# High and low rows side by side: the high weights' gate and up products in one pass of 512 columns

## The chip, the cores and the metric

The kernel runs on one core of a Trainium2 chip. The metric is the device time of one execution in microseconds (us). TensorE (PE) multiplies, ScalarE (ACT) and VectorE (DVE) work element by element, GpSimd (POOL) does small sums and gathers, SyncE (SP) issues most DMAs. "PEld" in the profile is TensorE's weight load, which runs beside its matmuls.

## The reference, cut to what matters

A block on 256 tokens of width 1024: a first layer (three mixers and an expert layer), then two layers with feed-forward stages, four in all (FFN0 to FFN3). The change touches only those:

```python
def swiglu(h, w_gate, w_up, w_down):          # D_MODEL 1024, D_FF 2816
    return (jax.nn.silu(h @ w_gate) * (h @ w_up)) @ w_down

# in second_block, for each of 2 layers, before and after its mixer:
f = swiglu(rms_norm_2(x, g[0]), w_ffn_gate[layer, 0], w_ffn_up[layer, 0], w_ffn_down[layer, 0])
x = x + 0.5 * rms_norm_2(f, g[1])
```

All is float32. The kernel gets that accuracy from reduced-precision matmuls (fp32r) by splitting each operand into a high part and the low rest, and adding three products: high x high, high x low, low x high.

## The kernel before, in words

**Panels.** Weights come in panels of 1 MB (128 partitions x 2048 words) through three slots. SP loads a panel into `raw`; ScalarE copies it to `hi` (L773), VectorE subtracts to get `lo` (L1359); TensorE uses both. Each engine follows one global order of panels, `PLAN` (L65 to L106), which also says which PSUM bank a panel's result goes to and how many evacuations it counts (`EVAC`). The semaphores are counters along this order: `lo_done` (panel split), `panel_used` (panel multiplied), `evacuated` (bank read out). A split of panel p waits until p-3 is used; a load waits until p-3 is split.

**Rows.** The normalized input lies transposed in `xh` and `xl` (L204, L205): 8 blocks k of 128 features, each with 256 token columns. Before the change they are two buffers.

**A feed-forward stage** (`ffn`, four copies of it: SP L527, ACT L1106, DVE L1913, PE L2597) has 11 steps of 256 inner features. Step 0 is the first pair (`first_pair`, L2569): its gate is a panel, its up weights lie in a spare buffer, both are multiplied token by token, and the product is turned by TensorE into bank 3. Steps 1 to 10 are alike. TensorE runs gate i and up i (`panel_a`: for each of two halves f of 128 features and each k three matmuls `exact3`, the weights stationary, 256 token columns moving, into one PSUM bank per panel: gate in bank 0, up in bank 1), then down i-1 (`down`: 24 matmuls of 512 columns into ACC). ScalarE applies silu to the gate's bank (L1113), VectorE multiplies with up's bank (L1922, result `ff_a`), ScalarE copies the high part `ah` (L1118), VectorE subtracts the low part `al` (L1927) and counts `ff_lo`. Down i-1 waits for `ff_lo` of step i-1, a whole gate and up after these were made.

**The end of an FFN.** After up 10, TensorE runs the first token tile of down 9 (12 matmuls), then waits for `ff_lo` of step 10 (L2641), whose parts are `fh` and `fl` in `oh` and `ol`, then down 10 and the rest. FFN0 to FFN2 also split a spare panel for the stage that follows (`split_spare`, ACT L1100, DVE L1872): on VectorE it stands ahead of the last product in program order. After an FFN comes `post` (norms, residual sum, transposes).

**Order.** Each engine's program is written out by hand, and each runs in order.

The line of all matmuls in the profile is L2144 (helper `mm`).

Of the kernel before, what the change touches and what calls it, by code (L numbers as in the profile page):

```python
# [20 lines left out]
F32, F32R = mybir.dt.float32, mybir.dt.float32r  # L21
# [5 lines left out]
P = 128  # L27
# [37 lines left out]
def plan_panels():  # L65

    plan = []

    def add(name, count, pieces=1, words=PANEL, banks=(0, 1), spare=0):
        for j in range(count):  # L70
            b = banks[j % len(banks)] if banks else None
            plan.append((name, pieces, words, b, (b is not None) + spare))

    add("sb", 6)
    add("nsa_q", 2, pieces=4)
    add("nsa_kv", 3)
    add("nsa_gate", 1, words=KD * N_GATES, banks=(1,))
    add("hg", 8, banks=(1,))
    for _ in range(3):
        add("merge", 4, banks=(1, 0))  # L80
        add("branch", 2, pieces=2, banks=())
    add("w_out", 4, banks=())
    add("peer_q", 3, banks=())
    add("peer_q", 1, pieces=0, banks=())

    def ffn(name):
        add(name, 1, spare=1)
        for _ in range(1, FF_STEPS):
            add(name, 2)
            add(name, 1, banks=())  # L90
        add(name, 1, banks=())

    ffn("ffn0")
    add("conv_in", 1, spare=1)
    add("conv_in", 1, banks=(2,))
    add("conv_in", 9, banks=(0, 1, 2))
    add("conv_out", 4, banks=())
    ffn("ffn1")
    add("kv", 1, spare=1)
    add("kv", 4)  # L100
    ffn("ffn2")
    add("q", 1, spare=1)
    add("q", 4)
    add("o", 4, banks=())
    ffn("ffn3")
    return plan  # L106
# [75 lines left out]
def build(nc, io):  # L182
    ctx = ExitStack()
    with ctx:
        place = {}

        def sb(name, shape, dt=F32):
            place[name] = -(-nc.sbuf_base // 32) * 32
            return ctx.enter_context(nc.sbuf_tensor(name, shape, dt))

        def over(name, shape, at, skip=0, dt=F32):

            return nc.alloc_sbuf_tensor_at(name, shape, dt, offset=place[at] + skip)

        def sem(name):
            return ctx.enter_context(nc.semaphore(name))
# [4 lines left out]
        lo = [sb(f"lo{s}", [P, PANEL], F32R) for s in range(SLOTS)]  # L201
        x = sb("x", [P, TT, D])
        xn = sb("xn", [P, TT, D])
        xh = sb("xh", [P, KD, T], F32R)  # L204
        xl = sb("xl", [P, KD, T], F32R)  # L205
        oh = sb("oh", [P, 3, PAIRS, T], F32R)
        ol = sb("ol", [P, 3, PAIRS, T], F32R)
        ah = sb("ah", [P, 2, T], F32R)
# [85 lines left out]
        rows = [over(f"rows{j}", [P, ROW], "oh", 4 * ROW * j)[:, :] for j in range(3)]  # L294
        rows += home[1:4]
        rows += [over(f"rows_{w}{s}", [P, ROW], f"{w}{s}")[:, :] for w in ("hi", "lo") for s in late]
        rows += [over(f"rows_{w}", [P, ROW], w)[:, :] for w in ("xh", "xl")]
        rows += [raw[late[1]][:, :], home[4], home[5], home[0]]
        EARLY = 12
        assert late[1] == FIRST["peer_q"] % SLOTS  # L300
# [26 lines left out]
        carve(2 * PANEL)  # L327
        ff_at = top[0]
        ff_s, ff_a = carve(2, T), carve(2, T)
        sq_dump = carve(4, 512, at=ff_at)  # L330
        causal = carve(len(BLOCKS), P)
        df_mx, df_sum, df_r = carve(4, TT), carve(4, TT), carve(4, TT)
# [22 lines left out]
        def bank(b):  # L355
            return PS[:, b, :] if b < 4 else ACC[:, b - 4, :]
# [62 lines left out]
        u_used, v_used, diag_ready = sem("u_used"), sem("v_used"), sem("diag_ready")  # L419
        best_ready, exp_done, gelu_done, act_ready = sem("best_ready"), sem("exp_done"), sem("gelu_done"), sem("act_ready")  # L420
        ff_hi, ff_lo = sem("ff_hi"), sem("ff_lo")
        cv_pad, cv_chain, cv_y, cv_hi, cv_lo = sem("cv_pad"), sem("cv_chain"), sem("cv_y"), sem("cv_hi"), sem("cv_lo")
        lam_loaded, lam_dots, lam_exped = sem("lam_loaded"), sem("lam_dots"), sem("lam_exped")
        df_staged, df_scored, df_chain, df_max = sem("df_staged"), sem("df_scored"), sem("df_chain"), sem("df_max")
# [4 lines left out]
        def wait(eng, s, value):  # L429

            if not isinstance(value, int) or value > 0:
                eng.wait_ge(s, value)

        def along(table, p, m=0, i=0):

            return table[p] + i * (table[p + m] - table[p]) if m else table[p]
# [330 lines left out]
        def _(act):  # L767
# [338 lines left out]
            def ffn(f, following=None):  # L1106
                p0 = FIRST[f"ffn{f}"]
                last = p0 + 3 * FF_STEPS - 2

                def silu(p, m=0, r=0):  # L1110
                    act.wait_ge(panel_used, p + m * r + 1)
                    act.wait_ge(evacuated, along(EVAC, p, m, r))
                    nc.scalar.activation(ff_s.rearrange("p f t -> p (f t)"), bank(BANK[p]), ACT.Silu).then_inc(evacuated, 1)  # L1113

                def upper(p, down_done, m=0, r=0, out=ah[:, :, :]):
                    act.wait_ge(evacuated, along(EVAC, p, m, r) + 2)
                    act.wait_ge(panel_used, down_done)
                    nc.scalar.activation(out, ff_a, ACT.Copy).then_inc(ff_hi, 1)  # L1118

                split(p0 + 1)  # L1120
                silu(p0)
                split(p0 + 2)

                act.wait_ge(ff_turned, f + 1)
                nc.scalar.activation(ah.rearrange("p f t -> p (f t)"), bank(3), ACT.Copy).then_inc(ff_hi, 1)

                with act.Fori(1, FF_STEPS - 1) as i:
                    split(p0 + 3, 3, i - 1)
                    split(p0 + 4, 3, i - 1)
                    silu(p0 + 1, 3, i - 1)  # L1130
                    split(p0 + 5, 3, i - 1)
                    upper(p0 + 1, p0 + 4 + 3 * (i - 1), 3, i - 1)

                i = FF_STEPS - 1
                split(p0 + 3, 3, i - 1)
                split(p0 + 4, 3, i - 1)
                if following is not None:
                    split_spare(following)
                silu(p0 + 1, 3, i - 1)
                upper(p0 + 1, p0, 3, i - 1, fh)  # L1140
                if last + 1 < NP:
                    split(last + 1)

# [201 lines left out]
        def _(dve):  # L1345
# [567 lines left out]
            def ffn(f, following=None):  # L1913
                p0 = FIRST[f"ffn{f}"]
                last = p0 + 3 * FF_STEPS - 2

                def product(p, i, m=0, r=0):

                    dve.wait_ge(evacuated, along(EVAC, p, m, r))
                    dve.wait_ge(panel_used, p + m * r + 1)  # L1920
                    wait(dve, ff_lo, FF_STEPS * f + i)
                    v.tensor_tensor(ff_a.rearrange("p f t -> p (f t)"), ff_s.rearrange("p f t -> p (f t)"), bank(BANK[p]), ALU.mult)\  # L1922
                        .then_inc(evacuated, 1)

                def rest(i, up=ah[:, :, :], out=al[:, :, :]):
                    dve.wait_ge(ff_hi, FF_STEPS * f + i + 1)
                    v.tensor_tensor(out, ff_a, up.bitcast(F32), ALU.subtract).then_inc(ff_lo, 1)  # L1927

                split(p0 + 1)
                dve.wait_ge(evacuated, EVAC[p0] + 1)  # L1930
                dve.wait_ge(spare_used, SPARE[f"ffn{f}"] + 1)
                v.tensor_tensor(ff_a.rearrange("p f t -> p (f t)"), ff_s.rearrange("p f t -> p (f t)"), bank(1), ALU.mult).then_inc(evacuated, 1)
                split(p0 + 2)

                dve.wait_ge(ff_hi, FF_STEPS * f + 1)
                v.tensor_tensor(al.rearrange("p f t -> p (f t)"), bank(3), ah.bitcast(F32).rearrange("p f t -> p (f t)"), ALU.subtract).then_inc(ff_lo, 1)

                with dve.Fori(1, FF_STEPS - 1) as i:
                    split(p0 + 3, 3, i - 1)
                    split(p0 + 4, 3, i - 1)  # L1940
                    product(p0 + 2, i, 3, i - 1)
                    split(p0 + 5, 3, i - 1)
                    rest(i)
                i = FF_STEPS - 1
                split(p0 + 3, 3, i - 1)
                split(p0 + 4, 3, i - 1)
                if following is not None:
                    split_spare(following)
                product(p0 + 2, i, 3, i - 1)
                rest(i, fh, fl)  # L1950
                if last + 1 < NP:
                    split(last + 1)
# [189 lines left out]
        def _(pe):  # L2142
# [454 lines left out]
            def ffn(f, stream):  # L2597
# [11 lines left out]
                def down(p, i, m=0, r=0, first=False):  # L2609
# [5 lines left out]
                            last = down_part(p, t, half, first=first)  # L2615
                    last.then_inc(panel_used, 1)

                first_pair(f"ffn{f}", stream)
                panel_a(p0 + 1)
                pe.wait_ge(evacuated, EVAC[p0] + 2)  # L2620
                rows = ff_a.rearrange("p f t -> p (f t)")
                for j in range(2):
                    for t in range(TT):
                        last = nc.tensor.transpose(bank(3)[:, j * T + t * P:j * T + (t + 1) * P],
                                                   rows[:, t * PC + j * P:t * PC + (j + 1) * P], ident[:, :])
                last.then_inc(ff_turned, 1)
                panel_a(p0 + 2)
                down(p0 + 3, 0, first=True)
                with pe.Fori(2, FF_STEPS - 1) as i:
                    panel_a(p0 + 1, 3, i - 1)  # L2630
                    panel_a(p0 + 2, 3, i - 1)
                    down(p0 + 3, i - 1, 3, i - 1)
                p = p0 + 3 * FF_STEPS - 5
                panel_a(p)
                panel_a(p + 1)
                begin(p + 2)
                pe.wait_ge(ff_lo, FF_STEPS * (f + 1) - 1)
                for half in range(2):
# [136 lines left out]
```

## Time and profile before

| | before |
|---|---|
| runs, median (lowest to highest) | 2068.1 us (2067.37 to 2069.46), 3 runs |
| profiled execution | 2067.32 us |
| its span | 2065.6 us |
| mean granted TensorE clock | 0.954 |
| TensorE busy | 1880.1 us, 91% |
| VectorE / ScalarE / GpSimd busy | 1283.1 / 779.2 / 417.8 us |
| instructions | 30992 |

The span runs from the first to the last instruction; the execution's time has 1.7 us around it. A busy TensorE is not TensorE at its peak: the end of a matmul is modelled, so times from start to start say what one costs.

### The profile page before, as it was taken

The numbers are of one execution on the slowest core, as the hardware profiler recorded it, in microseconds if no ns is written. First come the engines' busy times: TensorE is split into PE (matmuls) and PEld (weight loads), VectorE is DVE, ScalarE is ACT, GpSimd is POOL, SyncE is SP. The second block draws the span as 40 slices with busy tenths as digits, with TensorE's granted clock in tenths as the row PEclk, the third lists the DMA queues.
The fourth block names the chain that finished last, engine by engine and source line by source line (L and its number), as shares of the span: only waits on it lengthen the run. The fifth ranks groups of instructions, "written<-read, shape, count | busy, mean of one in ns | idle before, by whom it ended". The sixth has DMA issues, their size and how long they took to land.

```text
span 2065.6 us, 30992 instructions
## 1 busy us (share of the span) xinstructions
PE 1880.1 (91%) x11358; PEld 1517.4 (73%) x11358; DVE 1283.1 (62%) x2536; ACT 779.2 (38%) x1309; POOL 417.8 (20%) x536
## 2 busy tenths in 40 slices
PE   7999999987777868788889999999999999879998
PEld 7999899943333323333479989999989999769997
DVE  4546856777777777777654456654464445666444
ACT  4446243222222222222253344443364334555333
POOL 4000000355545554556310000000000000110000
PEclk9989999999988988988999999999999999879999
DMA  8323355699999999999965555555655555414552
GB/s 234 103 70 115 82 162 165 245 417 422 422 422 422 421 421 422 422 422 422 403 211 188 184 183 171 167 192 183 201 165 185 188 187 183 143 46 159 183 183 102
DMA packets 231417, 496.74 MB, mean 240 GB/s; under 512 B 21654, under 2 KB 182567, under 8 KB 198567
## 3 DMA queue, kind: packets, MB, share of 16 engines
q1 hardware_dynamic: 188432, 221.36, 34.0%
q0 software_dynamic: 38224, 273.04, 32.1%
q10 hardware_dynamic: 4678, 1.21, 0.3%
q8 instruction: 56, 0.92, 0.2%
q14 instruction: 27, 0.21, 0.0%
HBM read 494.53 MB, written 1.05 MB: 240 GB/s over the span
## 4 chain that ended last, share of the span: by engine, by line
PE 68%; DMA 15%; DVE 7%; POOL 4%; issue 3%; ACT 2%; DVEq 0%; POOLq 0%; ACTq 0%
PE ps L2144 43%; PE acc L2144 24%; DMA rows_xl<-in_peer_uv,idx_now 14%; POOL rows_lo L714 1%; DMA rows_lo<-in_peer_uv,idx_now 1%; POOL rows_xh L714 1%; DVE arena L1746 0%; DVE arena L1750 0%; DVE arena L1753 0%; DVE lo L1359 0%; POOL rstd L629 0%; POOL idx_now L707 0%; DVE arena L2093 0%; DVE arena L1575 0%; DVE arena L2095 0%
## 5 line engine op out<-in xcount | busy, mean ns | idle before, releaser
L1359 DVE TENSOR_TENSOR lo<-raw,hi 128x2048 fp32r<-128x2048 f32 x198 | 451.8, 2284 | 318.4 <-ACT hi L773 318.3
L2144 PE MATMUL ps<-xh,hi 128*128 128x256 f32 x1896 | 540.3, 285 | 2.6 <-DVE xl L1380 2.1
L2144 PE MATMUL ps<-xl,hi 128*128 128x256 f32 x1896 | 538.0, 284 | 0.0
L2144 PE MATMUL ps<-xh,lo 128*128 128x256 f32 x1896 | 538.0, 284 | 0.0
L773 ACT ACTIVATE hi<-raw 128x2048 fp32r<-128x2048 f32 x198 | 376.4, 1904 | 264.9 <-PE ps L2144 230.4
L2144 PEld LDWEIGHTS ps<-xh,hi 128*128 128x128 f32 x1896 | 364.6, 192 | 5.9 <-issue 4.3
L2144 PEld LDWEIGHTS ps<-xl,hi 128*128 128x128 f32 x1896 | 364.7, 192 | 1.5
L2144 PEld LDWEIGHTS ps<-xh,lo 128*128 128x128 f32 x1896 | 364.6, 192 | 0.1
L624 POOL TENSOR_SCALAR ss<-ss 128x1 f32<-128x1 f32 x28 | 9.4, 337 | 1029.5 <-ACT arena L1155 871.9
L2144 PE MATMUL acc<-rows,diag 128*128 128x512 f32 x192 | 115.6, 766 | 78.3 <-ACT diag L1074 76.5
L2144 PE MATMUL acc<-arena,diag 128*128 128x512 f32 x384 | 174.5, 600 | 6.5 <-ACT diag L1074 5.9
L2144 PEld LDWEIGHTS acc<-rows,diag 128*128 128x128 f32 x192 | 46.2, 249 | 146.9 <-issue 131.1
L2144 PEld LDWEIGHTS acc<-arena,diag 128*128 128x128 f32 x384 | 72.4, 191 | 102.0 <-issue 85.2
L1775 DVE SCALAR_TENSOR_TENSOR arena<-arena,xn 128x1024 f32<-128x1024 f32 x90 | 109.0, 1224 | 43.9 <-DMA arena<-in_peer_uv,idx_now 43.9
L1074 ACT ACTIVATE diag<-ident,arena 128x128 f32<-128x128 f32 x240 | 76.7, 390 | 153.0 <-DVE arena L1784 145.9
L2144 PE MATMUL acc<-hi,ah 128*128 128x512 f32 x320 | 125.0, 391 | 0.0
L2144 PE MATMUL acc<-lo,ah 128*128 128x512 f32 x320 | 125.0, 391 | 0.0
L2144 PE MATMUL acc<-hi,al 128*128 128x512 f32 x320 | 124.5, 389 | 0.0
L1070 ACT ACTIVATE arena<-arena 128x4 f32<-128x4 f32 x60 | 12.4, 207 | 293.8 <-DVE arena L1775 154.4
L714 POOL DMA_INDIRECT arena<-in_peer_uv,idx_now x96 | 110.4, 1150 | 38.4 <-issue 26.6
L2144 PE MATMUL acc<-rows_lo,diag 128*128 128x512 f32 x128 | 72.0, 713 | 35.1 <-ACT diag L1074 34.1
L2144 PEld LDWEIGHTS acc<-rows_lo,diag 128*128 128x128 f32 x128 | 27.5, 226 | 79.1 <-ACT diag L1074 45.7
(410 smaller groups left out, 3313.0 us busy)
## 6 DMA issues: line engine op xcount, KB each, us to landing
raw<-in_w_ffn_gate SPq DMA_DIRECT2D x44, 1024.0 KB, 5.3
raw<-in_w_ffn_down SPq DMA_DIRECT2D x44, 1024.0 KB, 5.0
raw<-in_w_ffn_up SPq DMA_DIRECT2D x41, 1024.0 KB, 5.4
raw<-in_w_in SPq DMA_DIRECT2D x29, 1024.0 KB, 5.3
raw<-in_w_conv_in SPq DMA_DIRECT2D x11, 1024.0 KB, 5.2
raw<-in_w_kv SPq DMA_DIRECT2D x6, 1024.0 KB, 5.3
raw<-in_w_out SPq DMA_DIRECT2D x4, 1024.0 KB, 5.1
raw<-in_w_conv_out SPq DMA_DIRECT2D x4, 1024.0 KB, 7.5
```

The costliest lines, as they stand in the source:

```text
L624: g.tensor_scalar(m, m, ss[:, k, TT + t:TT + t + 1], BIAS[name], ALU.add, ALU.add).then_inc(rstd_step, 1)
L714: g.indirect_dma_start(out=rows[k], out_offset=None, in_=io["peer_uv"], in_offset=bass.IndirectOffsetOnAxis(ap=idx_now[:, k:k + 1], axis=0))\
L773: nc.scalar.activation(hi[s][:, 0:WORDS[p]], raw[s][:, 0:WORDS[p]], ACT.Copy).then_inc(hi_done, 1)
L1070: nc.scalar.activation(pe_gelu[:, own], pe_h[:, own], ACT.Gelu).then_inc(gelu_done, 1)
L1074: nc.scalar.activation(diag[:, k % DIAGS, :], ident[:, :], ACT.Copy, scale=pe_act[:, k:k + 1]).then_inc(diag_ready, 1)
L1359: v.tensor_tensor(lo[s][:, 0:WORDS[p]], raw[s][:, 0:WORDS[p]], hi[s][:, 0:WORDS[p]].bitcast(F32), ALU.subtract).then_inc(lo_done, 1)
L1775: v.scalar_tensor_tensor(out=rows[k][:, 0:D], in0=rows[k][:, 0:D], scalar=1.0, in1=xn[:, t, :], op0=ALU.mult, op1=ALU.mult, accum_out=pe_h ...
L2144: return nc.tensor.matmul(out, l, r, start=first, stop=last)
```

## The change

`xh` and `xl` become two views of one buffer, `xboth`, in which the 256 high columns and the 256 low columns of a block k lie side by side. In steps 1 to 10 of an FFN a new function `wide` replaces `panel_a`: the high weights are multiplied with all 512 columns at once, the low weights with the 256 high columns. A panel's result then takes two banks (one for each half h): in each, the left 256 columns hold high x high + low x high, the right 256 columns high x low. Gate uses banks 0 and 1, up banks 2 and 3. ScalarE copies the right halves out (`cross`), VectorE adds them to the left halves (`gate_sum`, and the first line of `product`), silu and the product then read SBUF. The first pair (step 0) is as before, but its product now counts `ff_done` in place of `evacuated`. The expert stage's row buffers 10 and 11 are laid over `xboth`. Its last unit runs row by row (L1199 to L1207, L2552 to L2567) in both kernels; the diff has nothing there.

```diff
 def ffn(name):
-        add(name, 1, spare=1)
+        add(name, 1)
...
-        xh = sb("xh", [P, KD, T], F32R)
-        xl = sb("xl", [P, KD, T], F32R)
+        xboth = sb("xboth", [P, KD, 2, T], F32R)
+        xh, xl = xboth[:, :, 0, :], xboth[:, :, 1, :]
...
+        ff_x = [carve(2, T) for _ in range(2)]
... ScalarE:
-                def silu(p, m=0, r=0):
-                    act.wait_ge(panel_used, p + m * r + 1)
-                    act.wait_ge(evacuated, along(EVAC, p, m, r))
-                    nc.scalar.activation(ff_s.rearrange("p f t -> p (f t)"), bank(BANK[p]), ACT.Silu).then_inc(evacuated, 1)
+                def cross(p, up, m=0, r=0):
+                    act.wait_ge(panel_used, p + m * r + 1)
+                    act.wait_ge(evacuated, along(EVAC, p, m, r) - 1)
+                    nc.scalar.activation(ff_x[up], PS[:, 2 * up:2 * up + 2, T:2 * T], ACT.Copy).then_inc(ff_cross, 1)
+
+                def silu(p, i, m=0, r=0):
+                    act.wait_ge(evacuated, along(EVAC, p, m, r) + 1)
+                    act.wait_ge(ff_done, FF_STEPS * f + i)
+                    nc.scalar.activation(ff_s, ff_s, ACT.Silu).then_inc(ff_silu, 1)
...
                 with act.Fori(1, FF_STEPS - 1) as i:
                     split(p0 + 3, 3, i - 1)
+                    cross(p0 + 1, 0, 3, i - 1)
                     split(p0 + 4, 3, i - 1)
-                    silu(p0 + 1, 3, i - 1)
+                    silu(p0 + 1, i, 3, i - 1)
+                    cross(p0 + 2, 1, 3, i - 1)
                     split(p0 + 5, 3, i - 1)
-                    upper(p0 + 1, p0 + 4 + 3 * (i - 1), 3, i - 1)
+                    upper(i, p0 + 4 + 3 * (i - 1))
 
                 i = FF_STEPS - 1
                 split(p0 + 3, 3, i - 1)
+                cross(p0 + 1, 0, 3, i - 1)
                 split(p0 + 4, 3, i - 1)
+                silu(p0 + 1, i, 3, i - 1)
                 if following is not None:
                     split_spare(following)
-                silu(p0 + 1, 3, i - 1)
-                upper(p0 + 1, p0, 3, i - 1, fh)
+                cross(p0 + 2, 1, 3, i - 1)
+                upper(i, p0, fh)
... VectorE:
+                def gate_sum(i):
+                    dve.wait_ge(ff_cross, 2 * ((FF_STEPS - 1) * f + i) - 1)
+                    v.tensor_tensor(ff_s, PS[:, 0:2, 0:T], ff_x[0], ALU.add).then_inc(evacuated, 1)
+
                 def product(p, i, m=0, r=0):
-                    dve.wait_ge(evacuated, along(EVAC, p, m, r))
-                    dve.wait_ge(panel_used, p + m * r + 1)
-                    wait(dve, ff_lo, FF_STEPS * f + i)
-                    v.tensor_tensor(... ff_a ..., ... ff_s ..., bank(BANK[p]), ALU.mult).then_inc(evacuated, 1)
+                    dve.wait_ge(ff_cross, 2 * ((FF_STEPS - 1) * f + i))
+                    v.tensor_tensor(ff_x[1], PS[:, 2:4, 0:T], ff_x[1], ALU.add).then_inc(evacuated, 1)
+                    dve.wait_ge(evacuated, along(EVAC, p, m, r) + 1)
+                    dve.wait_ge(ff_silu, (FF_STEPS - 1) * f + i)
+                    dve.wait_ge(ff_lo, FF_STEPS * f + i)
+                    v.tensor_tensor(ff_a, ff_s, ff_x[1], ALU.mult).then_inc(ff_done, 1)
...
                 i = FF_STEPS - 1
                 split(p0 + 3, 3, i - 1)
+                gate_sum(i)
                 split(p0 + 4, 3, i - 1)
                 if following is not None:
                     split_spare(following)
                 product(p0 + 2, i, 3, i - 1)
... TensorE:
+                def wide(p, up, m=0, r=0, second=None):
+                    begin(p, m, r)
+                    wh, wl = views(p, KD)
+                    for h in range(2):
+                        if h and second:
+                            pe.wait_ge(*second)
+                        out, c = bank(2 * up + h), slice(h * P, (h + 1) * P)
+                        for k in range(KD):
+                            both = xboth[:, k, :, :].rearrange("p a t -> p (a t)")
+                            if k < KD - 1:
+                                mm(out, wh[:, k, c], both, k == 0, False)
+                                mm(out[:, 0:T], wl[:, k, c], xh[:, k, :], False, False)
+                            else:
+                                mm(out[:, 0:T], wl[:, k, c], xh[:, k, :], False, False)
+                                last = mm(out, wh[:, k, c], both, False, True)
+                    last.then_inc(panel_used, 1)
+
                 first_pair(f"ffn{f}", stream)
-                panel_a(p0 + 1)
-                pe.wait_ge(evacuated, EVAC[p0] + 2)
+                pe.wait_ge(evacuated, EVAC[p0 + 1])
+                wide(p0 + 1, 0, second=(ff_done, FF_STEPS * f + 1))
+                pe.wait_ge(ff_done, FF_STEPS * f + 1)
...
-                panel_a(p0 + 2)
+                wide(p0 + 2, 1, second=(ff_lo, FF_STEPS * f + 1))
                 down(p0 + 3, 0, first=True)
                 with pe.Fori(2, FF_STEPS - 1) as i:
-                    panel_a(p0 + 1, 3, i - 1)
-                    panel_a(p0 + 2, 3, i - 1)
+                    wide(p0 + 1, 0, 3, i - 1)
+                    wide(p0 + 2, 1, 3, i - 1)
                     down(p0 + 3, i - 1, 3, i - 1)
```

VectorE's loop has `gate_sum(i)` between its first two splits, in the same way.

## Rows read from the trace of the kernel before

**Rows 1.** The page, its part 1: busy us, share of the span, instructions.

```profile
PE 1880.1 (91%) x11358; PEld 1517.4 (73%) x11358; DVE 1283.1 (62%) x2536; ACT 779.2 (38%) x1309; POOL 417.8 (20%) x536
```

**Rows 2.** Chain of waits in time (start, length); then a step of FFN0 by windows.

```profile
1194.83 11.51 PE ps L2144 x96
1206.34 5.47 PE acc L2144 x24
...
2048.19 10.92 PE acc L2144 x48
...
core 0: us, PE busy (x) PEld busy (x) DVE busy (x) ACT busy (x) POOL busy (x), PEclk, DMA share, GB/s
1109.93:1126.91 16.98, 16.98 (x123) 16.02 (x122) 8.26 (x5) 6.75 (x5) 0.00 (x0) 1.00 0.59 185
```

**Rows 3.** Instructions in time (start, length, engine), TensorE, from down to gate, FFN0.

```profile
1194.44 0.39 PE L2144 MATMUL acc<-hi,al 128*128 128x512 f32 x1
1194.67 0.28 PE L2144 MATMUL ps<-xh,hi 128*128 128x256 f32 x1
1194.78 0.28 PE L2144 MATMUL ps<-xl,hi 128*128 128x256 f32 x1
```

**Rows 4.** Instructions in time, TensorE: first and last of 25 matmuls of 128 columns.

```profile
94.79 0.28 PE L2144 MATMUL ps<-hi,xl 128*128 128x128 f32 x1
...
97.47 0.28 PE L2144 MATMUL ps<-hi,xl 128*128 128x128 f32 x1
```

**Rows 5.** Groups by line and shape: count, busy us, mean ns; silu from PSUM.

```profile
L1113 ACT ACTIVATE arena<-ps 128x512 f32<-128x512 f32 x44 | 25.6, 581 | 6.6 <-PE ps L2144 6.5
```

**Rows 6.** Start of FFN1: chain of waits (up 1), then VectorE's instructions in time.

```profile
1355.62 5.75 PE ps L2144 x48
...
1356.28 0.69 DVE L1936 TENSOR_TENSOR al<-ps,ah 128x512 fp32r<-128x512 f32 x1 [3.87 <-ACT ah L1125]
```

**Rows 7.** End of FFN0: instructions in time, ScalarE, VectorE, TensorE.

```profile
1217.66 1.92 ACT L773 ACTIVATE hi<-raw 128x2048 fp32r<-128x2048 f32 x1 [3.38 <-PE ps L2144]
1219.48 1.90 ACT L1104 ACTIVATE spare_hi<-arena 128x2048 fp32r<-128x2048 f32 x1
...
1219.61 2.29 DVE L1359 TENSOR_TENSOR lo<-raw,hi 128x2048 fp32r<-128x2048 f32 x1 [3.00 <-ACT hi L773]
1221.82 2.28 DVE L1875 TENSOR_TENSOR spare_lo<-arena,spare_hi 128x2048 fp32r<-128x2048 f32 x1
...
1223.16 0.40 PE L2144 MATMUL acc<-hi,ah 128*128 128x512 f32 x1
```

**Rows 8.** End of FFN0: chain of waits, with its end in TensorE's next part.

```profile
1223.37 0.73 DVE spare_lo L1875
1224.10 0.61 DVE arena L1922
...
1224.74 0.64 ACT oh L1118
...
1225.40 0.70 DVE ol L1927
...
1226.24 3.02 PE acc L2144 x12
```

**Rows 9.** End of FFN3: instructions in time, TensorE's first down matmul, VectorE's product.

```profile
2048.03 0.40 PE L2144 MATMUL acc<-hi,ah 128*128 128x512 f32 x1
...
2048.28 0.69 DVE L1922 TENSOR_TENSOR arena<-arena,ps 128x512 f32<-128x512 f32 x1 [1.52 <-PE ps L2144]
```

**Rows 10.** TensorE after a long and a shorter wait; last, the window behind the latter.

```profile
1046.33 0.69 PE L2544 MATMUL ps<-ident,xn 128*128 128x128 f32 x2 [6.75 <-DVE xn L1907]
...
1048.50 0.42 PE L2144 MATMUL ps<-lo,xh 128*128 128x256 f32 x1
...
1050.63 0.40 PE L2144 MATMUL ps<-hi,xl 128*128 128x256 f32 x1
...
1315.21 0.39 PE L2144 MATMUL acc<-hi,oh 128*128 128x256 f32 x1 [2.29 <-DVE ol L2038]
...
1315.21:1334.00 18.79, 18.79 (x156) 18.77 (x156) 12.87 (x12) 9.35 (x13) 1.70 (x4) 1.00 0.52 168
```

More of the change, by code:

```diff
@@ L296, in build @@
         rows += [over(f"rows_{w}{s}", [P, ROW], f"{w}{s}")[:, :] for w in ("hi", "lo") for s in late]
-        rows += [over(f"rows_{w}", [P, ROW], w)[:, :] for w in ("xh", "xl")]
+        rows += [over(f"rows_x{j}", [P, ROW], "xboth", 4 * ROW * j)[:, :] for j in range(2)]
         rows += [raw[late[1]][:, :], home[4], home[5], home[0]]
@@ L421, in build @@
         ff_hi, ff_lo = sem("ff_hi"), sem("ff_lo")
+        ff_cross, ff_silu, ff_done = sem("ff_cross"), sem("ff_silu"), sem("ff_done")
         cv_pad, cv_chain, cv_y, cv_hi, cv_lo = sem("cv_pad"), sem("cv_chain"), sem("cv_y"), sem("cv_hi"), sem("cv_lo")
@@ L1108, in ffn, with upper @@
                 last = p0 + 3 * FF_STEPS - 2
-                def silu(p, m=0, r=0):
+                def cross(p, up, m=0, r=0):
                     act.wait_ge(panel_used, p + m * r + 1)
-                    act.wait_ge(evacuated, along(EVAC, p, m, r))
-                    nc.scalar.activation(ff_s.rearrange("p f t -> p (f t)"), bank(BANK[p]), ACT.Silu).then_inc(evacuated, 1)
-                def upper(p, down_done, m=0, r=0, out=ah[:, :, :]):
-                    act.wait_ge(evacuated, along(EVAC, p, m, r) + 2)
+                    act.wait_ge(evacuated, along(EVAC, p, m, r) - 1)
[4 more added lines that the diff above has]
+                    nc.scalar.activation(ff_s, ff_s, ACT.Silu).then_inc(ff_silu, 1)
+                def upper(i, down_done, out=ah[:, :, :]):
+                    act.wait_ge(ff_done, FF_STEPS * f + i + 1)
                     act.wait_ge(panel_used, down_done)
@@ L1120, in ffn @@
                 split(p0 + 1)
-                silu(p0)
+                act.wait_ge(panel_used, p0 + 1)
+                act.wait_ge(evacuated, EVAC[p0])
+                nc.scalar.activation(ff_s.rearrange("p f t -> p (f t)"), bank(0), ACT.Silu).then_inc(evacuated, 1)
                 split(p0 + 2)
@@ L1915, in ffn @@
                 last = p0 + 3 * FF_STEPS - 2
+                def gate_sum(i):
+                    dve.wait_ge(ff_cross, 2 * ((FF_STEPS - 1) * f + i) - 1)
+                    v.tensor_tensor(ff_s, PS[:, 0:2, 0:T], ff_x[0], ALU.add).then_inc(evacuated, 1)
                 def product(p, i, m=0, r=0):
-                    dve.wait_ge(evacuated, along(EVAC, p, m, r))
-                    dve.wait_ge(panel_used, p + m * r + 1)
-                    wait(dve, ff_lo, FF_STEPS * f + i)
-                    v.tensor_tensor(ff_a.rearrange("p f t -> p (f t)"), ff_s.rearrange("p f t -> p (f t)"), bank(BANK[p]), ALU.mult)\
-                        .then_inc(evacuated, 1)
+                    dve.wait_ge(ff_cross, 2 * ((FF_STEPS - 1) * f + i))
[4 more added lines that the diff above has]
+                    v.tensor_tensor(ff_a, ff_s, ff_x[1], ALU.mult).then_inc(ff_done, 1)
                 def rest(i, up=ah[:, :, :], out=al[:, :, :]):
@@ L1931, in ffn @@
                 dve.wait_ge(spare_used, SPARE[f"ffn{f}"] + 1)
-                v.tensor_tensor(ff_a.rearrange("p f t -> p (f t)"), ff_s.rearrange("p f t -> p (f t)"), bank(1), ALU.mult).then_inc(evacuated, 1)
+                v.tensor_tensor(ff_a.rearrange("p f t -> p (f t)"), ff_s.rearrange("p f t -> p (f t)"), bank(1), ALU.mult).then_inc(ff_done, 1)
                 split(p0 + 2)
@@ L1945, in ffn @@
                 split(p0 + 3, 3, i - 1)
+                gate_sum(i)
                 split(p0 + 4, 3, i - 1)
@@ L2626, in ffn @@
                 last.then_inc(ff_turned, 1)
-                panel_a(p0 + 2)
+                wide(p0 + 2, 1, second=(ff_lo, FF_STEPS * f + 1))
                 down(p0 + 3, 0, first=True)
                 with pe.Fori(2, FF_STEPS - 1) as i:
-                    panel_a(p0 + 1, 3, i - 1)
-                    panel_a(p0 + 2, 3, i - 1)
+                    wide(p0 + 1, 0, 3, i - 1)
+                    wide(p0 + 2, 1, 3, i - 1)
                     down(p0 + 3, i - 1, 3, i - 1)
                 p = p0 + 3 * FF_STEPS - 5
-                panel_a(p)
-                panel_a(p + 1)
+                wide(p, 0)
+                wide(p + 1, 1)
                 begin(p + 2)
```

## The prediction

> **What bounds the kernel now.** I read the page's busy shares first: TensorE is busy 91% of the span [rows 1]. The edited code is the four feed-forward stages (FFN0 to FFN3), which lie in the last half, so I took the chain of waits in order of time there. One step of an FFN stands in it as two pieces with nothing between: 96 matmuls of 256 columns (gate and up) in 11.51 us and 24 of 512 columns (down) in 5.47 us. In the window view of such a step TensorE is busy 16.98 of 16.98 us, VectorE 8.26, ScalarE 6.75, DMA a 0.59 share, at a clock of 1.00 [rows 2]. TensorE is the bound of a step, and by more than 8 us. Two places are different: the end of each FFN, where the last down product waits for the last gated activations (below), and its start.
>
> **The matmuls.** Per weight block k and half h the kernel now issues three matmuls of 256 columns: high weights times high rows, high weights times low rows, low weights times high rows. The change issues one of 512 columns (high weights times both) and one of 256. Columns are the same, 768; one matmul and one weight load go. The unit prices are start-to-start times at full clock: 11.51/96 = 119.9 ns for 256 columns, 5.47/24 = 227.9 ns for 512 [rows 2]; the rows one by one show the same 0.11 to 0.12 us and 0.23 us, also at the border between the two kinds [rows 3]. Hence 359.7 ns become 347.8 ns, a saving of 11.9 ns: what is saved is the part of a matmul that does not grow with its columns. A step has 2 panels x 16 groups = 32 groups, 0.38 us; 10 steps of 4 FFNs (the first pair of each FFN is left as it was) have 1280 groups, **15.2 us**. The mix of 512 and 256 on the same weights is not in the trace. Bounds: at one end 512 columns cost twice 256 (no gain, 359.7 ns); at the other every fixed part is gone and only the growth of 108.0 ns per 256 columns is left, 324 ns (46 us saved). I take 347.8, since both kinds of matmul stand in the rows at these prices.
>
> Is a 256-column matmul held by its weight load? Matmuls of 128 columns follow each other in 2.68/24 = 112 ns [rows 4], so a load has a floor of about that, just below 119.9. For the 512-column rows the load cannot be the limit, and they still cost 14.6 ns above 512 columns at 2.4 GHz (213.3 ns), against 13.2 ns for 256. So I count the fixed part as real, per matmul. A rule speaks against that. The Trainium skill ("TensorE: Matmul & The Clock Gate", Back-to-back issue gap) gives N/2.4 + 2.5 ns for isolated matmuls at full clock: by it merging two saves about 2.5 ns, 3.2 us in all by this estimate, less than the waits below cost. The trace's 227.9 ns against its 215.8 does not agree with it.
>
> **The new halves sum, in a step.** The gate's low-row half can't be added in PSUM any more. ScalarE copies it out (128x512 from PSUM, 581 ns in the like rows [rows 5]; I take 0.60, bounds 0.55 to 0.70 for its split address), VectorE adds it to the other half (as the present product from PSUM, 0.69), ScalarE applies silu from SBUF. For up: copy 0.60, add 0.69, then the product, now from SBUF, 0.69. Per step ScalarE gains 1.2 us and VectorE 1.4: 8.0 and 9.6 us of a 16.6 us step. The work queued behind the new waits on these two engines is the weight splits (copy 1.9, subtract 2.3 us). With time from the first gate matmul: copy of gate 5.8, ScalarE's split of gate i+1 6.3, VectorE's add 6.5, its split 8.3 to 10.5; TensorE wants that panel at 16.6. Copy of up 11.4, add 12.0, product 12.7, split of up i+1 to about 16.1; wanted at 22.2. The activations themselves are wanted at 27.7 and are ready at 18. All of it is hidden, with 6 us or more to spare; if that cover were gone, 2.6 us per step would show. The next load of a slot is issued when a split ends, some 0.4 us later than now, and a step's DMA share of 0.59 [rows 2] leaves it room for more than that. Gate uses banks 0 and 1, up 2 and 3, so the next gate needs the gate's sum (7.1 against 16.6).
>
> **At an FFN's start.** The second half of gate 1 writes bank 1 and waits for the first product, which starts as the first pair ends and takes 0.69 us; the first half lasts 2.8 us. The second half of up 1 writes bank 3 and waits for the low part of the turned activations: that starts 0.7 us after up 1 does (1356.28 against 1355.62) and ends at 1.4 [rows 6]. Both cost nothing, by 1.4 us or more. Strides of the xh and xl views change no row length; the two row buffers laid over them keep their bytes.
>
> **At an FFN's end** there is no cover. After up 10 TensorE has 12 down matmuls (2.73 us), then needs the last activations. Now, in FFN0: first of the 12 at 1223.16 [rows 7], the next part at 1226.24, so it stands 0.35 us; the chain names spare_lo, product, upper, rest [rows 8]. In FFN3 (no spare) the product starts 0.25 us after that first matmul and nothing waits [rows 2, 9]. After the change, for FFN3, from the first of the 12: copy 0.25, add 0.87, product 1.59, upper 2.31, rest 2.97 to 3.67, TensorE 3.81 (steps of 0.72, 0.72, 0.66 and 0.14 as in [rows 8]): it waits 1.08 us. For FFN0 to 2 VectorE is the gate. From the first gate matmul of the last step: ScalarE copy 5.82, split 6.33, silu 8.15, spare copy 8.65 to 10.55; VectorE sum 6.45, split 8.28 to 10.49 (ScalarE to VectorE 1.95, a split's slot 2.21, both from [rows 7]), spare 10.58 to 12.78; only then the add for up, which ScalarE's copy had ready at 12.0. Product 13.50, upper 14.23, rest 14.89 to 15.58, TensorE 15.73. It was free at 11.13 + 2.73 = 13.86: a wait of 1.87, 1.52 more than now. The stage behind shifts by the same amount: its first weight split and its norm both follow these instants. Price: 3 x 1.52 + 1.08 = **5.6 us** (bounds 4.0 to 7.5: engine steps 0.1 us shorter or longer each, and the spare split in front of the add or not).
>
> **Sum.** The profiled execution took 2067.3 us (span 2065.6); 2067.3 - 15.2 + 5.6 = 2057.7. The median of the runs shown is 0.8 above the profiled one, so I forecast **2058.5 us**, own range 2054 to 2062.5 (saving per group 10.4 to 13.4 ns).
>
> **Rivals.** (a) *The clock falls at the FFN ends*, slower. For: a gap of 6.75 us left the matmuls behind it at 0.21 us each, twice the price (2.13/10), for 12 of them. Against: after a wait of 2.29 us the next 18.8 us were granted 1.00 [rows 10], and mine are 1.1 and 1.9. Place: the 12 down matmuls on the path behind each wait and a dozen of the next stage. Price: 12 x 0.213 + 12 x 0.094 = 3.7 us each, 14.8 in all: 2073. It turns the sign from 2.4 us per FFN. (b) *The change doesn't give what merging promises*: the cost follows columns, or the fixed part is a load floor that only 256-column matmuls show, so that a group saves nothing. Then 2067.3 + 5.6, with 0.8: 2073.7; with a group saving up to the 4.4 ns that pay for the ends it lies between that and 2068. By the rule of the Trainium skill named above it would be 2070.5. For: the 128-column floor of 112 ns. Against: 227.9 is 11.9 below 2 x 119.9. (c) *More than promised*: the loads of a 256-column group stand 94% of the time (16.02 of 16.98 us in the step's window), and with one load in three gone the remaining 256-column matmul drops to its growth, 108 ns: 12 ns more per group, 15 us: 2043. Against it is the 14.6 ns of the 512-column rows. (d) *The ends cost twice* (the copy queued behind something else on ScalarE, 2.8 us per FFN): 2064.
>
> **How the numbers follow.** Forecast 0.72, (a) 0.05, (b) 0.07, (c) 0.08, (d) 0.08. 0.2% is 4.1 us, about what this kernel's measurement tells from no change, so faster means below 2064.0. The forecast, (c) and half of (d) count there, and a little of the forecast falls short: 0.82. Within: half of (d), half of (b), the rest of the forecast: 0.09. Slower, above 2072.2: (a) and half of (b): 0.09. The range holding 8 in 10 is 2050 to 2064: it leaves out (a), (b) and (c)'s far end.
>
> **What would show it.** A step of 16.60 us in the chain, gate and up in 11.13; 64 matmuls a step there, of 0.23 and 0.12 us in turn; waits on the last rest of 1.9 us in FFN0 to 2 and 1.1 in FFN3; no wait of TensorE elsewhere in the FFNs; clock 1.00 throughout. I am wrong if the pair of matmuls takes more than 352 ns or less than 343, or if TensorE waits inside the loop.

## The result, and the profile after

The changed kernel takes 2064.3 us (median of 13 runs, 2061.7 to 2065.7) against 2068.7 us (13 runs, 2067.1 to 2071.8): ratio 0.9977, 95% interval 0.9969 to 0.9985. It is 4.4 us faster (3.1 to 6.4 by the interval), where 9.6 us were forecast; it lies 0.3 us above the upper end of the range (2050 to 2064). The profiled execution took 2064.9 us with a span of 2063.0 (2067.3 and 2065.6 before).

The chain of waits in order of time (start, length, engine) of the changed kernel, one step of FFN0, beside [rows 2]:

```profile
1177.46 11.28 PE ps L2165 x64
1188.73 5.45 PE acc L2165 x24
```

A step of it by windows (sum, then busy of PE, PEld, DVE, ACT, POOL, then clock, DMA share, GB/s):

```profile
1127.30:1144.02 16.72, 16.72 (x89) 14.31 (x89) 9.65 (x7) 7.76 (x7) 0.00 (x0) 1.00 0.59 188
```

64 matmuls stand where 96 stood, TensorE is still busy without a gap at full clock, and VectorE (9.65) and ScalarE (7.76) carry what was forecast (9.6 and 8.0). But gate and up take 11.28 us, not 11.13. A step is 16.72 against 16.98: 0.26 us, 10.4 us over 40 steps, where 15.2 were forecast. Of the 10.4 us, 9.2 are the merge's (11.51 to 11.28 us); the rest is in the down products, 5.44 to 5.45 us where 5.47 stood, which the forecast had left unchanged (more on it behind e6).

The same step's matmuls in order of time (start, length), beside [rows 3]:

```profile
1194.02 0.39 PE L2165 MATMUL ps<-xboth,hi 128*128 128x512 f32 x1
1194.24 0.28 PE L2165 MATMUL ps<-xboth,lo 128*128 128x256 f32 x1
1194.36 0.40 PE L2165 MATMUL ps<-xboth,hi 128*128 128x512 f32 x1
1194.59 0.28 PE L2165 MATMUL ps<-xboth,lo 128*128 128x256 f32 x1
1194.71 0.40 PE L2165 MATMUL ps<-xboth,hi 128*128 128x512 f32 x1
```

From one start to the next, means over some 70 of each kind in three steps: 234.8 ns for a 512 with a 256 behind it, 116.9 for a 256 with a 512 behind it. The sum of a pair, 11.28/32 = 352.5 ns, is what the time goes by; 347.8 was forecast.

The end of FFN0 in order of time: VectorE, ScalarE's copy of up, and of TensorE the first of the 12 down matmuls and its next part, beside [rows 7, 8]:

```profile
1219.00 2.29 DVE L1372 TENSOR_TENSOR lo<-raw,hi 128x2048 fp32r<-128x2048 f32 x1 [1.11 <-ACT hi L775]
1221.32 2.29 DVE L1888 TENSOR_TENSOR spare_lo<-arena,spare_hi 128x2048 fp32r<-128x2048 f32 x1
1223.53 0.68 DVE L1938 TENSOR_TENSOR arena<-ps,arena 128x512 f32<-128x512 f32 x1
1224.25 0.69 DVE L1942 TENSOR_TENSOR arena<-arena 128x512 f32<-128x512 f32 x1
1225.64 0.69 DVE L1946 TENSOR_TENSOR ol<-arena,oh 128x512 fp32r<-128x512 f32 x1 [0.69 <-ACT oh L1125]
...
1222.21 0.60 ACT L1115 ACTIVATE arena<-ps 128x512 f32<-128x512 f32 x1 [0.92 <-PE ps L2165]
...
1222.01 0.40 PE L2165 MATMUL acc<-hi,ah 128*128 128x512 f32 x1
...
1226.48 0.47 PE L2165 MATMUL acc<-hi,oh 128*128 128x512 f32 x1 [1.58 <-DVE ol L1946]
```

This went as predicted: ScalarE's copy is done at 1222.81, but the add for up (L1938) starts at 1223.53, when VectorE has finished with the spare panel, and TensorE stands idle 1.58 us. That counts from the modelled end of its last matmul. From start to start, as the prediction counted, it is 1226.48 - 1222.01 - 2.73 = 1.74 us at this end (1.87 forecast) and 1.06 in FFN3 (1.08 forecast). The view of waits (total us, times, longest), the kernel before and then the changed one:

```profile
PE acc L2144 <- DVE ol L1927: 0.5, 3, 0.2
```

```profile
PE acc L2165 <- DVE ol L1946: 5.6, 4, 1.6
```

The four ends lose 5.1 us more than before (forecast 5.6). 10.4 - 5.1 = 5.3 us. The medians show 4.4; the 0.9 us between them lie within the interval and are not traced to anything. The trace agrees with the sum: of 2.6 us between the spans, the stretches that hold the FFNs (first pair to resumed down product, and so on) bring 5.1; 1.1 are lost before the first FFN, 1.5 in conv_out. The experiments show both losses to vary between executions of one kernel (e10 and e11).

### The profile page after: what moved, and what is told of

It is laid out like the page before. It is cut to its first block, busy times and chain, and to the rows that moved or that the text cites. A ratio compares the mean times of both kernels' runs of the same rounds, so it can differ in the third digit from the quotient of the medians.

```text
span 2063.0 us, 28808 instructions
## 1 busy us (share of the span) xinstructions
PE 1876.0 (91%) x10078; PEld 1453.7 (70%) x10078; DVE 1338.0 (65%) x2616; ACT 820.5 (40%) x1389; POOL 419.9 (20%) x536
## 4 chain that ended last, share of the span: by engine, by line
PE 67%; DMA 14%; DVE 8%; issue 4%; POOL 4%; ACT 2%; DVEq 0%; POOLq 0%; ACTq 0%
PE ps L2165 42%; PE acc L2165 24%; DMA rows_x<-in_peer_uv,idx_now 12%; POOL rows_lo L716 1%; DMA arena<-in_peer_uv,idx_now 1%; DMA rows_lo<-in_peer_uv,idx_now 1%; POOL rows_x L716 1%; DVE lo L1372 0%; POOL rstd L631 0%; DVE arena L1759 0%; DVE arena L1763 0%; DVE arena L2114 0%; DVE arena L1766 0%; ACT hi L775 0%; POOL idx_now L709 0%
## 5 line engine op out<-in xcount | busy, mean ns | idle before, releaser
L2165 PE MATMUL ps<-xboth,hi 128*128 128x512 f32 (+1 forms) x2512 | 674.0, 343 | 2.6 <-DVE xboth L1393 2.1
L2165 PE MATMUL ps<-xboth,lo 128*128 128x256 f32 x1896 | 508.8, 282 | 0.0
L2165 PEld LDWEIGHTS ps<-xboth,hi 128*128 128x128 f32 x2512 | 426.2, 191 | 49.5 <-issue 4.3
L2165 PEld LDWEIGHTS ps<-xboth,lo 128*128 128x128 f32 x1896 | 360.4, 190 | 14.4
L2165 PE MATMUL acc<-rows,diag 128*128 128x512 f32 x192 | 117.3, 775 | 75.2 <-ACT diag L1076 73.4
L2165 PE MATMUL acc<-arena,diag 128*128 128x512 f32 x384 | 172.7, 595 | 6.9 <-ACT diag L1076 6.5
L2165 PEld LDWEIGHTS acc<-rows,diag 128*128 128x128 f32 x192 | 46.9, 253 | 144.8 <-issue 130.8
L2165 PEld LDWEIGHTS acc<-arena,diag 128*128 128x128 f32 x384 | 72.0, 190 | 101.0 <-issue 84.1
L1115 ACT ACTIVATE arena<-ps 128x512 f32<-128x512 f32 x80 | 47.9, 598 | 210.1 <-PE ps L2165 210.1
L2165 PE MATMUL acc<-hi,ah 128*128 128x512 f32 x320 | 124.8, 390 | 0.0
L2165 PE MATMUL acc<-hi,al 128*128 128x512 f32 x320 | 124.5, 389 | 0.0
L2165 PE MATMUL acc<-lo,ah 128*128 128x512 f32 x320 | 124.5, 389 | 0.0
L2165 PE MATMUL acc<-rows_lo,diag 128*128 128x512 f32 x128 | 75.8, 746 | 35.7 <-ACT diag L1076 34.7
L2165 PE MATMUL ps<-hi,xboth 128*128 128x256 f32 (+1 forms) x496 | 98.7, 294 | 7.5 <-DVE xboth L1882 3.9
L2165 PEld LDWEIGHTS ps<-hi,xboth 128*128 128x128 f32 x496 | 82.5, 200 | 10.4 <-DVE xboth L1621 4.1
```

The lines of the kernel that those rows point to most:

```text
L1115: nc.scalar.activation(ff_x[up], PS[:, 2 * up:2 * up + 2, T:2 * T], ACT.Copy).then_inc(ff_cross, 1)
L2165: return nc.tensor.matmul(out, l, r, start=first, stop=last)
```

## The experiments

Line numbers shift by a few between the kernels; L2165 and L2186 are `mm`. "Changed" is the kernel after the change.

**e1, sorted by length.** In `wide`:

```diff
-                        for k in range(KD): ... (512, 256 in turn; the last of a half is a 512)
+                        for k in range(KD - 1):
+                            mm(out, wh[:, k, c], both[k], k == 0, False)
+                        for k in range(KD):
+                            mm(out[:, 0:T], wl[:, k, c], xh[:, k, :], False, False)
+                        last = mm(out, wh[:, KD - 1, c], both[KD - 1], False, True)
```

> Edit: in each half of a panel the matmuls are sorted, seven of 512 columns first, then the eight of 256, then the last of 512; same matmuls, same weights, only two changes of length per half in place of some fifteen. In the changed kernel a pair of 512 and 256 takes 11.28/32 = 352.5 ns, where 347.8 was forecast from unmixed rows. Theory A (the alternation of lengths costs the missing 4.7 ns per pair): gate and up of a step take 11.13 to 11.17 us, a step 16.60, the run is about 5 us faster than the changed kernel. Theory B (a matmul of 512 columns over the rows' buffer costs more than one over a weight panel, about 233 ns, wherever it stands): gate and up stay at 11.28 us and the time stays within 1 us.

Measured: 2060.4 us (5 runs, ratio to before 0.9961, interval 0.9947 to 0.9975), 3.9 us below the changed kernel, where about 5 were expected; a step fell by 0.11 us, 4.4 us in 40 steps. Chain of waits:

```profile
1176.62 11.15 PE ps L2165 x64
1187.77 5.46 PE acc L2165 x24
```

0.13 of the missing 0.15 us of gate and up come back by order alone. Theory A stands: having the two lengths in turn costs.

**e2, only 512 columns.** `mm(out[:, 0:T], wl[:, k, c], xh[:, k, :], ...)` becomes `mm(out, wl[:, k, c], both, ...)`.

> Edit: the low weights too are multiplied with all 512 columns, so that gate and up run over 512 columns only, 64 matmuls of 512 a step (more arithmetic than needed). Theory A (alternation costs): 64 x 227.9 = 14.59 us for gate and up. Theory B (the 512-column matmul over the rows' buffer costs about 233 ns): 64 x 233 = 14.9 us. A step gains 3.3 to 3.6 us over the changed kernel, the whole some 135 to 145 us.

Measured: 14.51 us, 226.7 ns each; 2187.2 us.

```profile
1176.01 14.51 PE ps L2165 x64
```

This is A's number, and a little less. A 512-column matmul over the rows' buffer is no dearer than one over a weight panel; B has fallen. There are as many matmuls as in the changed kernel and each of the shorter ones is made longer, so a step costs 3.2 us more, and the run is 123 us longer. The last line of the expectation has the size about right (14.59 - 11.28 = 3.3 us a step), but calls it a gain; it is a loss. It comes out below its 135 to 145 us: 40 x 3.2 is 129 us, this run's ends wait 3.6 us in all in place of 5.6, and its first FFN began 3.8 us earlier.

**e3, the merge undone.**

```diff
-                            mm(out, wh[:, k, c], both, k == 0, False)
+                            mm(out[:, 0:T], wh[:, k, c], xh[:, k, :], k == 0, False)
+                            mm(out[:, T:2 * T], wh[:, k, c], xl[:, k, :], False, False)
```

> Edit: the merge alone is undone; the 512-column matmul becomes two of 256 with the same weights into the left and the right half of the bank; layout, copies, sums and waits of the change stay. My account (the merge gives 7.2 ns per group, 9.2 us in all; the ends cost 5.6 us): gate and up 11.51 us a step, the time is 5 to 6 us above the kernel before and 9 us above the changed one. The rival, that the halves added outside PSUM slow the matmuls themselves (port or bank traffic): gate and up take more than 11.51 us, 11.6 or more.

Measured: 2074.3 us (9 runs, ratio 1.0029, 1.0019 to 1.0039), 5.7 us above before, 10.0 above changed.

```profile
1179.03 11.51 PE ps L2165 x96
```

The two parts come apart: sums and waits outside PSUM cost 5 to 6 us (5 to 6 expected), the merge brings 10 (9 expected; the down products are back at 5.47 us too). Copies and adds beside the matmuls don't slow them: 11.51 us, as in [rows 2].

**e4, the spare split early.** In the last step, `split_spare(following)` stands right behind `split(p0 + 3, ...)` on ScalarE and VectorE.

> Edit: in the last step of FFN0 to FFN2 the spare panel's split stands right behind the first weight split of the step, ahead of the gate's copy and sum, on ScalarE and VectorE. If VectorE's place in the queue is what made the wait at those ends 1.9 us, it falls to 1.1 us as in FFN3: 0.8 us for each of three, 2.3 us faster than the changed kernel. The rival, that the chain of copy, add, product, upper and rest alone sets the wait: no change beyond 0.5 us.

Measured: 2061.9 us (7 runs, ratio 0.9969, 0.9957 to 0.9980), 2.3 us below changed. The intervals of the two ratios overlap; what carries the reading is the trace, where the ends wait 2.0 us less in all:

```profile
PE acc L2165 <- DVE ol L1946: 3.6, 4, 0.9
```

Each of the four ends now waits 0.9 us, which is FFN3's wait in the changed kernel. VectorE's queue was the gate of the other three, as the prediction had it.

**e5, the short products in the right half.** `out[:, 0:T]` of the low weights' products becomes `out[:, T:2 * T]`.

> Edit: the low weights' products (256 columns) go into the right half of the bank, beside high times low; the order 512, 256, 512, 256 stays. So a 512-column matmul no longer begins on the columns that the matmul before it wrote. In the changed kernel a 512-column matmul takes 234.8 ns before a 256 and a 256-column one 116.8 ns before a 512. Theory A1 (the extra 4 to 5 ns per pair come from writing the same PSUM columns twice in a row): gate and up fall from 11.28 to about 11.13 us a step. Theory A2 (they come from the change of length, that is from a weight load that has to fit behind a matmul of 256 columns before one of 512): it stays at 11.28.

**e6, in twos.** 512, 512, 256, 256 in turn; the last 512 of a half is moved to its end.

> Edit: two matmuls of 512 columns, then two of 256, and so on; each half has about half as many changes of length. If each entry into a 512 behind a 256 costs a fixed 4.5 to 8 ns, gate and up take about halfway between the changed kernel's 11.28 and the sorted run's 11.15, 11.21 us. If the penalty comes from the mix as such, it stays at 11.28.

Measured: e5 11.28 us for gate and up, e6 11.23. The chains of waits, e5 and then e6:

```profile
1077.23 11.28 PE ps L2165 x64
```

```profile
1077.91 11.23 PE ps L2165 x64
```

Writing the same PSUM columns twice running is not the cause: e5 moves them and changes nothing, and in e2 every matmul writes the columns of the one before it, at 226.7 ns. Fewer changes of length cost less: a half enters a 512 from a 256 seven times in the changed kernel, four times in e6, once in e1, so 28, 16 and 4 a step, for 11.28, 11.23 and 11.15 us.

It is not a fixed price per entry, though. The traces show where it falls, by starts, as means over some 27 steps. In the kernel before, which has one such entry a step, the down product's first five matmuls of 512 columns take 233, 236, 228, 233 and 231 ns, and all behind them 227; the first two of 256 columns behind a 512 take 113 and 119 ns, and all behind them 120. So one change there and one back cost 26 - 8 = 18 ns when the rows of one length are long. The first and the sixth of those 512s:

```profile
1206.18 0.40 PE L2144 MATMUL acc<-hi,ah 128*128 128x512 f32 x1
...
1207.34 0.39 PE L2144 MATMUL acc<-hi,al 128*128 128x512 f32 x1
```

Five starts in 1.16 us are 232 ns each. In the changed kernel the 512s don't settle at 227 between two changes: from the second on, all but two of a step's gate and up take 232 to 241 ns, and those two 224. At the prices of long rows, 226.7 and 119.9 ns, a whole step (gate, up and down) would take 16.53 us in the changed kernel; it takes 16.72. The 0.19 us over it stand for 28 entries, e6 has 0.15 for 16, e1 0.08 for 4: the fewer the entries, the more each of them costs, and the less all of them together. It also accounts for the down products: the [rows 2] figure of 5.47 us, from which the 227.9 ns were read, had one entry in it.

**e7, the three mends together.** Matmuls sorted, spare split early, and the last step's up chain cut by half panels:

```diff
+                        if halves and not h:
+                            last.then_inc(up_half, 1)
... ScalarE, last step
+                act.wait_ge(up_half, f + 1)
+                act.wait_ge(ff_done, FF_STEPS * f + i)
+                nc.scalar.activation(ff_x[1][:, 0, :], PS[:, 2, T:2 * T], ACT.Copy).then_inc(x_half, 1)
+                act.wait_ge(d_half, f + 1)
+                nc.scalar.activation(fh[:, 0, :], ff_a[:, 0, :], ACT.Copy).then_inc(h_half, 1)
... the same for half 1 behind panel_used; VectorE: add, product, rest of half 0, then of half 1
```

> Edit: three parts together: matmuls sorted by length within a half (as in e1), the spare panel's split ahead of the gate's sum in the last step (as in e4), and in the last step the up panel's chain cut in two, so that copy, add, product, upper and rest for the first 128 features run while TensorE is on the second 128. Expected: step 16.61 us against 16.98 (40 x 0.37 = 14.8 us), no wait of TensorE for the last rest, or below 0.2 us (before: 1.0 us over three ends). 2068.6 - 14.8 - 1.0 = 2052.8 us, 2051 to 2055. If the ends' wait were not the halved chain's length but something behind it (norm, weight split of the next stage), the time would stay at about 2058.

Measured: 2055.9 us (5 runs, 2053.3 to 2056.2; before 2070.1 on the same chip; ratio 0.9927, 0.9913 to 0.9941). Chain of waits at the end of FFN0:

```profile
1210.42 11.15 PE ps L2186 x64
1221.57 5.75 PE acc L2186 x24
```

The 24 down matmuls go through in 5.75 us with 0.15 us lost at the switch; the view of waits names no wait for the last rest at any end. The gain, 14 to 15 us, is about what the change was forecast to bring before the ends' price, and it beats both kernels. The median is 1 us above the range I gave, which started from 2068.6 us for the kernel before; in these runs that kernel took 2070.1. This execution's trace also shows the conv_out loss of 1.5 us (below) and a first layer that ended late.

**e8, the halved chain alone.**

> Edit: the changed kernel with the last step's chain cut in two alone (spare split and order of matmuls as in the change). On VectorE the spare's subtract still stands ahead of both halves and ends at about 12.8 us of the step, so both halves queue up behind it: add, product, upper, rest of the first half, then the second: the wait falls by 0 to 0.5 us in FFN0 to FFN2 and by 0.9 to 1.1 in FFN3. 1 to 2.5 us faster than the changed kernel.

Measured: 2064.8 us (10 runs, 2063.8 to 2068.5, ratio 0.9977), no gain over changed: a miss. View of waits (total us, times, longest):

```profile
PE acc L2186 <- DVE ol L1992: 6.8, 3, 2.3
```

The chain of waits right behind the second of them, and then a window of 5 us from there:

```profile
1518.44 4.58 PE acc L2186 x12
```

```profile
1518.44:1523.44 5.00, 5.00 (x15) 4.05 (x16) 2.98 (x2) 2.27 (x4) 0.00 (x0) 0.66 0.05 14
```

FFN3's wait is gone, but the other three grew from 1.6 to 2.3 us: behind the spare's subtract VectorE now does six half operations (0.42 us each for 128x256, against 0.69 for 128x512) and waits for ScalarE twice. And behind two of these three waits the clock fell: 12 down matmuls took 4.58 us in place of 3.0, with a mean granted clock of 0.66 in the window. This is rival (a)'s mechanism, at a wait of 2.3 us; at 1.6 us it did not happen in either trace of the changed kernel.

**e9, 512 with 384; e12, 384 alone.** The low weights' products go over `both[:, 0:384]`; in e12 the high weights' too, from k = 1 on, which leaves out their product with the last 128 low-row columns.

> Edit: the low weights are multiplied with 384 of the 512 columns (more arithmetic than needed), so that 512 alternates with 384 in place of 256. Unmixed prices give 226.7 for 512 and 160.0 + 13.3 = 173.3 ns for 384, 400.0 ns a pair, 12.80 us for gate and up. Theory L (the penalty is a weight load, about 112 ns, that does not fit behind a 256-column matmul's 106.7 ns; behind 384 columns it fits): 12.80 us. Theory C (a change of length costs, whatever the lengths): 28 entries a step of 5.4 ns more, 12.95 us.

> Edit: both matmuls of a group run over 384 columns, except for the first of each half over 512 (left out of the computation: the high weights' product with the last 128 low-row columns, for k from 1 up). It prices a matmul of 384 columns in a stream of its own kind, which no run has shown; e9's pair of 512 and 384 took 410.9 ns against 400.0 from assumed unmixed prices. If the fixed part is 13.3 ns for 384 too (173.3 ns): 4 x (226.7 + 15 x 173.3) = 11.31 us for gate and up, and all of e9's 10.9 ns is the price of mixing. If 384 columns cost more by themselves, about 179.5 ns, and mixing costs the 4.7 ns of the changed kernel: 11.68 us.

Measured, e9 (2135.9 us), then e12 (2068.0 us):

```profile
1114.60 13.15 PE ps L2165 x64
```

```profile
1177.38 11.37 PE ps L2165 x64
```

384 columns among their like cost 173.3 ns by starts (174.4 with the matmuls behind a 512 counted in), so the fixed part is 13.3 ns there too. A pair of 512 and 384 costs 13.15/32 = 410.9, 10.9 above its unmixed prices; for 512 and 256 it is 352.5 against 226.7 + 119.9, 5.9 above. Theory L has fallen: behind 384 columns (160 ns) a weight load of 112 ns has ample room, and the penalty grew. Theory C's direction stands, its size does not (12.95 us expected). What in the chip makes a change of length cost is left open.

**e10 and e11, both kernels traced again.**

> Edit: none, the kernel before, for its trace a second time. Question: does the conv_out stretch behind TensorE's wait of 2.3 us (156 matmuls, 18.99 us in the first trace of before, 20.48 in that of after) depend on the kernel or on the execution? If on the execution, both 18.98 and 20.47 occur in either kernel; if the change causes it, the kernel before shows 18.99 again.

> Edit: none, the changed kernel, for its trace a second time, with the same question. The FFN steps are expected at 16.72 us again, the waits at the FFN ends at 1.6, 1.6, 1.6 and 0.8 us by the view of waits.

Measured: the same stretch (156 matmuls of conv_out) in the chains of after, e10 (before again) and e11 (after again):

```profile
1315.35 20.48 PE acc L2165 x156
```

```profile
1316.90 20.47 PE acc L2144 x156
```

```profile
1315.32 18.98 PE acc L2165 x156
```

And the first 5 us of it by windows, after and then e11 (in windows of 1 us the granted clock of the first is 0.50 from 1316.35 to 1319.35):

```profile
1315.35:1320.35 5.00, 5.00 (x29) 5.00 (x30) 4.07 (x2) 4.49 (x3) 0.00 (x0) 0.66 0.00 0
```

```profile
1315.32:1320.32 5.00, 5.00 (x41) 5.00 (x42) 4.07 (x2) 4.50 (x3) 0.00 (x0) 1.00 0.00 0
```

Both lengths occur in both kernels, behind the same wait of 2.2 to 2.3 us; over all 14 traces of this case it is the long one in 8. The 1.5 us belong to the execution, not to the change. The start of the first FFN stage (its transposes) came at 1043.6 to 1047.8 us in the 14 traces of this case, 1046.3 and 1047.6 in two of the same kernel; that loss is of the same sort. The FFN steps (16.72) and ends (5.6 in all) of e11 repeat those of after.

## Why the prediction missed, by its own steps

- *What bounds a step*: right. TensorE is busy 16.72 of 16.72 us, and no wait for the new sums appears in the loop.
- *The matmuls*: the step that failed. The mechanism is right (e3: undoing the merge costs 10.0 us), its term was mis-sized: 11.9 ns a group and 15.2 us forecast, 7.2 ns and 9.2 us measured (10.4 with the down products, which the forecast had unchanged). I priced a pair as the sum of two unmixed rows, 347.8 ns. Both unit prices hold in their own streams (119.9; 226.7, e2; the 227.9 had one change of length in it), but in turn they make 352.5, 5.9 above 346.6. I had written that the mix was not in the trace and that a pair above 352 ns would prove me wrong; yet [rows 3], a single change from 512 to 256, can't price a sequence that changes every time, and I took its 0.23 and 0.11 us for proof.
- *The page's rule*: the Trainium skill ("TensorE: Matmul & The Clock Gate", Back-to-back issue gap) gives N/2.4 + 2.5 ns for isolated matmuls. No run here agrees: 119.9, 173.3 and 226.7 ns for 256, 384 and 512 columns are 13.2 to 13.4 ns above N/2.4. By its 2.5 ns the sign would have turned (2070.5 us). The fixed part was real, as I had counted it.
- *The new halves sum, and an FFN's start*: right, both hidden.
- *An FFN's end*: right in mechanism and near in size, 5.6 us forecast, 5.1 in the waits, and e4 shows VectorE's queue as the gate of three of the four.
- *Rivals*: (a) did not occur at the ends here, but e8 shows its mechanism from 2.3 us of wait, at 1.6 us a time and not 3.7. (b) did not happen: the merge saves 7.2 ns per group, more than the 4.4 that pay for the ends. It names the side on which my price was off. (c) and (d) did not happen.
- *The range*: 0.3 us too low at its upper end. My own bounds for a group went up to no gain at all; the narrow range (2054 to 2062.5) took in only savings of 10.4 ns and more, and the one of 8 in 10, with the other terms as forecast, of 7.6 ns and more. It should have reached for the unmeasured mix.

## What to carry to other kernels

Price a pattern from rows of the same pattern: the cost of a matmul depends here on the lengths of those before it, so sort matmuls by length (0.13 us of 11.28 a step, and free) before merging or splitting more. When work is moved out of PSUM onto other engines, look first at the places without cover, the last step of a loop; there a chain can be shortened by halves, but only when the queue ahead of it has been cleared (e4 before e8). Together the mends took the gain from 4.4 to about 14 us.

## What the runs showed of the hardware that I had not expected

- Two moving lengths in turn cost more than each by itself: 5.9 ns per pair for 512 with 256, 10.9 for 512 with 384, at full clock, not removed by writing other PSUM columns (e5). The price is not paid at the change alone: behind one entry into 512 columns five matmuls take 233, 236, 228, 233 and 231 ns before 227 is back.
- TensorE's clock fell from 2.4 to 1.2 GHz (granted 1.00 to 0.50) behind waits of 2.2 to 2.3 us in some executions and not in others of the same kernel (conv_out: 8 of 14 traces); each fall cost 1.5 to 1.6 us. Which of them it is, no row tells.
- Halving an elementwise operation on VectorE from 128x512 to 128x256 saves 0.27 of 0.69 us, not half.
